# Combine after the experts: who weights the first gathered row, and when GpSimd starts its next loads

## The chip, the cores and the metric

The kernel runs on 1 core of one Trainium2 chip. Its metric is the time on the device of one execution in microseconds (us); where several executions are shown, their median counts. The core has TensorE (PE, matmuls; its weight loads are shown as PEld), VectorE (DVE), ScalarE (ACT), GpSimd (POOL) and SyncE (SP, which here only starts DMAs). The engines run their own instruction streams and meet at semaphores.

## The reference, cut to what matters

Two transformer-like blocks on one sequence of 1024 tokens with 1024 channels, in fp32. The first block ends with a mixture of experts: each token picks one group and in it its two best experts, and adds their outputs, weighted, to the state `h`:

```python
e_weight = jax.nn.softmax(e_val, axis=-1) * g_weight
...
act = jax.nn.silu(gate) * up * combine[:, :, None].astype(x.dtype)
out = jnp.einsum('nef,efd->nd', act, w_down)
...
h = h + hierarchical_moe(rms_norm(h, norm_ffn_g[layer]), ...)
return rms_norm(h, norm_final_g)
```

The second block normalises that state again, multiplies it by `w_in_2`, and runs three mixers (GLA, S5 and RG-LRU), of which S5 has the constants that this text calls S5's loads. Its output is projected, added to the state, and goes through a convolutional feed-forward network.

## The kernel before, in words

State and activations lie transposed in SBUF: `hT` holds the state `h` as 128 partitions by 8 channel groups by 1024 tokens (4 MB). The experts work on tokens that were scattered into slots by expert; ACT stores their results as 31 blocks of 128 slots in device memory (`y_slots`, L1899). The order of the work on each engine is the order in which the code issues it; there is no scheduler. The place of the change lies between the last expert block and the first matmul of the second block.

**Gather.** GpSimd issues 16 indirect DMAs (L982). For each tile t of 128 tokens there are two: the rows of every token's first choice go to `YG[2t]`, those of its second choice to `YG[2t+1]`, each 128x1024 fp32. Both raise `y_gathered[t]` by 16.

**Combine.** For each of the 8 tiles (I call the steps by these names from here on):

- *weight*: DVE multiplies the first rows by `w1` of the token (L2717, in place).
- *blend*: DVE multiplies the second rows by `w2` and adds the weighted first rows (L2718); this raises `ysum_added`.
- *turn*: PE transposes the sum, 8 transposes into a PSUM bank (L1461).
- *add*: DVE adds the bank to the 128 columns of `hT` that belong to the tile (L2724); this raises `ysum_ready`.
- *square*: ACT squares these columns (L1912) into one of two tiles.
- *sums*: PE multiplies the squares by two vectors of gains, 16 matmul records (L1467), and ACT copies the two rows of sums out (L1916).

DVE's program order is weight 0, blend 0, weight 1, blend 1, add 0, weight 2, blend 2, add 1, and so on: a tile's add stands behind the blend of the tile after it. PE's order is turn 0, turn 1, sums 0, turn 2, sums 1. ACT's is square 0, square 1, row 0, square 2, row 1.

**The norm and the projection.** When all sums are there, PE turns them (L1473), DVE and ACT form two roots, and PE spreads them over the partitions (L1479). DVE then makes the 8 normalised groups (L2756), ACT rounds each (L1921), and DVE forms the rest that the rounding left (L2763) and writes it over `hT`. PE's projection by `w_in_2` takes these in turn (L1117 to L1120); its first product starts with the first rest.

**Parking the state.** Since the rests are written over `hT`, SyncE stores `hT` to device memory first (`h_keep`, 4 MB, L806), as soon as the eighth add is done. DVE waits for its landing after the first L2756:

```python
if k == 0:
    dve.wait_ge(parked, PARKED + 16)
```

**S5's loads.** Behind the gathers GpSimd waits for the same eighth add (L985) and then issues `s5_b` (1 MB, L986), `s5_c` (0.25 MB, L987) and two turn tables of 1 MB (L990), and splits a small matrix (L997, L999). DVE waits for `s5_b` and `s5_c` (`s5_loaded`, L2766) before L2770, behind the last L2763; the turn tables are first read by L2835.

Of the kernel before, what the change touches and what calls it, by code (L numbers as in the profile page):

```python
# [10 lines left out]
NT = D // P  # L11
HALF = 512
DH = 64
NH = 16
# [77 lines left out]
def build(nc, xT, params, w_in, w_out, w_moe, w_in2, w_out2, w_up, w_down, dil_strip, na_strip, s5_b, s5_c, zeros, out):  # L92
    f32, i32, u32 = mybir.dt.float32, mybir.dt.int32, mybir.dt.uint32
    ALU, ACT, AX = mybir.AluOpType, mybir.ActivationFunctionType, mybir.AxisListType
# [10 lines left out]
    with ctx:  # L105
# [3 lines left out]
        def sem(name):  # L109
            return ctx.enter_context(nc.semaphore(name))  # L110
# [61 lines left out]
        def mat(name, c=0, n=P):  # L172
# [21 lines left out]
        y_gathered = [sem(f"y_gathered{i}") for i in range(NT)]  # L194
        routed, xtm_ready = sem("routed"), sem("xtm_ready")
        xT_ready, up_ready, hT_ready, y_ready, ysum_ready = (
            sem("xT_ready"), sem("up_ready"), sem("hT_ready"), sem("y_ready"), sem("ysum_ready"))
# [12 lines left out]
        merge_diff, merge_exp, weights_ready, merged = sem("merge_diff"), sem("merge_exp"), sem("weights_ready"), sem("merged")  # L210
        parked, vt2_ready, low_split = sem("parked"), sem("vt2_ready"), sem("low_split")
# [40 lines left out]
        PARKED = 32 * (U_OUT2 - U_IN2)  # L252
# [51 lines left out]
        def done(n):  # L304

            return n + 1 - sum((c["use"] < n) + (c["root_use"] is not None and c["root_use"] < n) for c in norms)
# [72 lines left out]
        def bank(n):  # L379

            return bank_of[n] if n in bank_of else (n + 2) % SLOTS if n >= P_OUT else n % SLOTS
# [251 lines left out]
        def R(name):  # L633
            a, n = RV[name]
            return routing[:, a:a + n]
# [10 lines left out]
        YG = [Wp[13 + i] for i in range(2 * NT)]  # L646
# [2 lines left out]
        TROW = Wp[4][0:2, :]  # L649
        gain_sums = small[:, 0:2, :]  # L650
        both_gains = small[:, 2, :]
        tsums = small[:, 4:6, :]
        troots = small[:, 6:8, :]

# [200 lines left out]
        def _(pool):  # L855
# [55 lines left out]
            for h in range(NH):  # L911
# [6 lines left out]
                if h == 2:  # L918
                    pool.wait_ge(qk_scaled, 16)
                    pool.wait_ge(vT_ready, 8)  # L920
                    a, b = MCOLS["low"], MCOLS["gkup"]
# [58 lines left out]
            for tt in range(NT):  # L980
                for r, name in enumerate(("p1i", "p2i")):
                    pool.indirect_dma_start(YG[2 * tt + r], None, y_slots,  # L982
                                            bass.IndirectOffsetOnAxis(ap=R(name)[:, tt:tt + 1].bitcast(u32), axis=0),
                                            bounds_check=NBLK * P - 1, oob_is_err=True).then_inc(y_gathered[tt], 16)
            pool.wait_ge(ysum_ready, NT)  # L985
            pool.dma_start(W[:, 10:12, :], s5_b).then_inc(s5_loaded, 16)  # L986
            pool.dma_start(Wp[18][:, 0:512], s5_c).then_inc(s5_loaded, 16)  # L987

# [695 lines left out]
        def _(act):  # L1684
# [183 lines left out]
            for tt in range(NT):  # L1868
                act.wait_ge(mm_done, done(P_XTM + tt))
                act.activation(Wp[tt], PS[bank(P_XTM + tt)][:, :], ACT.Copy,  # L1870
                               scale=std[:, n_ffn["index"] % 4, tt:tt + 1]).then_inc(xtm_ready, 1)
# [32 lines left out]
                        stage(t - lag)  # L1904

            act.activation(root_of_eps[:, 2 * NT - 1:2 * NT], epsc[:], ACT.Sqrt)
            for t in range(NT + 1):
                if t < NT:
                    act.wait_ge(ysum_ready, t + 1)
                    if t >= 2:  # L1910
                        act.wait_ge(mm_done, done(P_TSUM[t - 2]))
                    act.activation(TSQ[t % 2].rearrange("p (k n) -> p k n", n=P), hT[:, :, t * P:(t + 1) * P],  # L1912
                                   ACT.Square).then_inc(tsq_ready, 1)
                if t >= 1:
                    act.wait_ge(mm_done, done(P_TSUM[t - 1]))
                    act.activation(TROW[:, (t - 1) * P:t * P], PS[bank(P_TSUM[t - 1])][0:2, 0:P], ACT.Copy).then_inc(tsum_taken, 1)  # L1916
# [278 lines left out]
        def _(dve):  # L2195
            links = [0]

            def link(ins):
                links[0] += 1
                ins.then_inc(dve_link, 1)  # L2200
                dve.wait_ge(dve_link, links[0])
# [58 lines left out]
            def tmp():  # L2260
                return small[:, free.pop(0), :]
# [48 lines left out]
            dt, a, b = tmp(), tmp(), tmp()  # L2310
# [402 lines left out]

            def ysum(t):
                a, b = YG[2 * t], YG[2 * t + 1]
                dve.wait_ge(y_gathered[t], 32)
                link(dve.tensor_scalar(a, a, R("w1")[:, t:t + 1], None, ALU.mult))  # L2717
                dve.scalar_tensor_tensor(out=b, in0=b, scalar=R("w2")[:, t:t + 1], in1=a, op0=ALU.mult,  # L2718
                                         op1=ALU.add).then_inc(ysum_added, 1)

# [6 lines left out]
            for t in range(NT + 1):  # L2727
                if t < NT:
                    ysum(t)
                if t >= 1:  # L2730
                    ysum_to_h(t - 1)
# [504 lines left out]
```

## Time and profile before

| | us |
|---|---|
| median of 3 runs (2275.1 to 2276.54) | 2276.37 |
| the profiled execution, its own time | 2275.51 |
| the profiled execution, its span | 2273.4 |
| PE busy in the span | 2101.2 (92%) |
| DVE busy | 1246.2 (55%) |
| ACT busy | 686.8 (30%) |
| POOL busy | 1133.8 (50%) |

The times of the page and of all rows count from the start of the span. The profile has one core; PE is busy nearly all the time, so a place where it stands idle is where another engine's chain can matter. The combine is one such place. A row's duration is the time of the instruction; what stands in brackets behind it is how long the engine was idle before and who ended that.

### The profile page before, as it was taken

What the parts mean: (1) busy time and instruction counts of PE and PEld (TensorE: products, weight loads), DVE (VectorE), ACT (ScalarE), POOL (GpSimd) and SP (SyncE); (2) the same over time, 40 slices, a digit from 0 to 9 for tenths busy, and PEclk for the clock granted to TensorE, in tenths of its full rate; (3) what the DMA queues carried; (4) which work ended last, traced back from release to release, by engine and by line L of the source; (5) the groups of instructions that cost most, each with busy time, mean ns of one, the idle gap of its engine ahead of it and who ended that gap; (6) DMA issues with size and microseconds to landing.
All of it is one profiled execution on the core that took longest, in us unless ns stands there. A gap on an engine that the chain in (4) does not pass through costs nothing.

```text
span 2273.4 us, 27040 instructions
## 1 busy us (share of the span) xinstructions
PE 2101.2 (92%) x9864; PEld 1649.2 (73%) x9864; DVE 1246.2 (55%) x1976; ACT 686.8 (30%) x1168; POOL 1133.8 (50%) x727
## 2 busy tenths in 40 slices
PE   7999999987967999996898998999799999999997
PEld 5888889986844666664674566688688888878886
DVE  7999335664241222225787866746777777730112
ACT  4110067666221111112310023221444444423221
POOL 4543346751747668003027750333588788725442
PEclk9999989989988999998999998999899999999999
DMA  6553165654466788217323201313133233295742
GB/s 251 204 213 121 47 169 160 179 165 186 148 239 251 285 308 315 103 73 283 119 75 110 105 25 37 130 38 121 65 113 114 108 111 111 102 343 186 260 133 69
DMA packets 110952, 350.95 MB, mean 154 GB/s; under 512 B 27065, under 2 KB 27321, under 8 KB 102905
## 3 DMA queue, kind: packets, MB, share of 16 engines
q1 hardware_dynamic: 63592, 226.09, 28.3%
q10 hardware_dynamic: 39680, 84.55, 10.4%
q0 software_dynamic: 7552, 38.60, 4.6%
q8 instruction: 82, 1.34, 0.2%
q14 instruction: 46, 0.37, 0.0%
HBM read 248.99 MB, written 108.07 MB: 157 GB/s over the span
## 4 chain that ended last, share of the span: by engine, by line
PE 59%; DVE 10%; issue 3%; POOL 3%; DMA 3%; ACT 2%; SPq 0%; DVEq 0%; ACTq 0%; POOLq 0%
PE ps L1150 5%; PE ps L1152 5%; PE ps L1151 5%; PE ps L1446 4%; PE ps L1180 3%; PE ps L1182 3%; PE ps L1181 3%; PE ps L1135 3%; PE ps L1137 3%; PE ps L1139 3%; PE ps L1430 2%; PE ps L1424 2%; PE ps L1426 2%; PE ps L1425 2%; PE ps L1346 1%
## 5 line engine op out<-in xcount | busy, mean ns | idle before, releaser
L1032 POOL TENSOR_TENSOR work_part<-ring,work_part 128x512 fp32r<-128x512 f32 x148 | 195.4, 1329 | 143.0 <-ACT work_part L2092 141.4
L1135 PE MATMUL ps<-work_part 128*128 128x512 f32 x832 | 262.1, 396 | 1.7 <-DVE work L2915 1.7
L1139 PE MATMUL ps<-work_part 128*128 128x512 f32 x832 | 256.7, 390 | 0.0
L869 POOL CAST work_part<-ring 128x1024 fp32r<-128x1024 f32 x44 | 49.3, 1120 | 286.1 <-PE ps L1139 168.6
L1137 PE MATMUL ps<-hT_part,work_part 128*128 128x512 f32 x608 | 187.9, 390 | 0.0
L1135 PEld LDWEIGHTS ps<-work_part 128*128 128x128 f32 x832 | 155.8, 188 | 39.4 <-issue 6.4
L1139 PEld LDWEIGHTS ps<-work_part 128*128 128x128 f32 x832 | 156.5, 188 | 32.8
L1150 PE MATMUL ps<-work_part 128*128 128x512 f32 x400 | 156.9, 392 | 12.9 <-ACT work L2124 11.1
L1032 POOL TENSOR_TENSOR work_part<-work,work_part 128x512 fp32r<-128x512 f32 x80 | 126.2, 1578 | 62.4 <-ACT work_part L2092 60.8
L1151 PE MATMUL ps<-work_part 128*128 128x512 f32 x400 | 156.6, 391 | 0.0
L1152 PE MATMUL ps<-work_part 128*128 128x512 f32 x400 | 156.5, 391 | 0.0
L2092 ACT ACTIVATE work_part<-ring 128x512 fp32r<-128x512 f32 x148 | 92.3, 630 | 179.9 <-PE ps L1182 72.3
L1180 PE MATMUL ps<-work_part 128*128 128x512 f32 x352 | 138.9, 394 | 7.1 <-POOL work_part L1032 6.3
L1181 PE MATMUL ps<-work_part 128*128 128x512 f32 x352 | 138.0, 392 | 0.0
L1182 PE MATMUL ps<-work_part 128*128 128x512 f32 x352 | 137.9, 392 | 0.0
L1137 PEld LDWEIGHTS ps<-hT_part,work_part 128*128 128x128 f32 x608 | 114.4, 188 | 24.1
L873 POOL TENSOR_TENSOR work_part<-ring,work_part 128x1024 fp32r<-128x1024 f32 x44 | 122.3, 2779 | 9.5 <-PE ps L1644 6.1
L961 POOL TENSOR_TENSOR experts_lo<-pages,experts_hi 128x1024 fp32r<-128x1024 f32 x48 | 114.5, 2386 | 11.9 <-DMA pages<-w_moe 8.5
L1446 PE MATMUL ps<-pages,work 128*128 x248 | 111.6, 592 | 1.6 <-DVE work L2695 1.6
L1346 PE MATMUL ps<-work,hT 128*128 128x64 f32 x864 | 107.4, 277 | 4.6 <-ACT hT L1799 4.6
L3084 DVE TENSOR_TENSOR hT<-ps,hT 128x512 f32<-128x512 f32 x16 | 11.1, 692 | 182.7 <-PE ps L1182 182.7
L1346 PEld LDWEIGHTS ps<-work,hT 128*128 128x128 f32 x864 | 105.2, 198 | 5.5 <-issue 3.0
(438 smaller groups left out, 4789.7 us busy)
## 6 DMA issues: line engine op xcount, KB each, us to landing
pages<-w_moe SPq DMA_DIRECT2D x15, 2048.0 KB, 10.9
ring<-w_up_units SPq DMA_DIRECT2D x44, 512.0 KB, 3.7
f_parts<-work_part ACTq DMA_DIRECT2D x44, 512.0 KB, 3.7
ring<-w_down_units SPq DMA_DIRECT2D x88, 256.0 KB, 3.0
work_part<-f_parts SPq DMA_DIRECT2D x88, 256.0 KB, 4.9
w_parts<-work_part SPq DMA_DIRECT2D x36, 512.0 KB, 3.6
work_part<-w_parts SPq DMA_DIRECT2D x36, 512.0 KB, 4.1
x_slots<-zeros ACTq DMA_DIRECT2D x31, 512.0 KB, 4.2
```

Source lines behind the costliest of these rows:

```text
L1032: pool.tensor_tensor(lo, src, hi.bitcast(f32), ALU.subtract).then_inc(wlo_ready, 1)
L1135: pe.matmul(ps[:, c], whi[:, w], hi[k][:, c], start=(k == 0), stop=False)
L1137: pe.matmul(ps[:, c], whi[:, w], lo[k][:, c], start=False, stop=False)
L1139: mm = pe.matmul(ps[:, c], wlo[:, w], hi[k][:, c], start=False, stop=(k == len(hi) - 1))
L1150: pe.matmul(ps, hi[:, w], xhi, start=(k == 0), stop=False)
L1151: pe.matmul(ps, hi[:, w], xlo, start=False, stop=False)
L1152: mm = pe.matmul(ps, lo[:, w], xhi, start=False, stop=(k == 3))
L1180: pe.matmul(ps, hi[:, w], xhi, start=(k == 0), stop=False)
L1181: pe.matmul(ps, hi[:, w], xlo, start=False, stop=False)
L1182: return pe.matmul(ps, lo[:, w], xhi, start=False, stop=(k == FF - 1))
L1346: mm = pe.matmul(ps[:, s_ * DH:(s_ + 1) * DH], PT[u % 2][:, c:c + P], v, start=(n == 0), stop=(n == len(values) - 1))
L1446: mm = pe.matmul(ps[:, half * HALF:(half + 1) * HALF], HAT[b % 2][:, f * P:(f + 1) * P], xw[:, bass.ds(pages[b] + 4 * S + f * S + half * H ...
```

## The change

ACT takes over the weighting: a new helper multiplies the first rows of a tile by `w1` in an `activation` with a scale for each partition. Two calls stand ahead of the loop over tiles, and one for tile t+2 behind the square of tile t. DVE drops its weight step, and the blend waits for ACT's count instead (`y_scaled`, which is the semaphore `merge_exp` used once more, so the order below shows it by that name). In GpSimd's stream the wait ahead of S5's loads is for the landing of `h_keep` in device memory instead of for the eighth add.

```diff
+        y_scaled, Y_SCALED = merge_exp, NH // 2
...
-            pool.wait_ge(ysum_ready, NT)
+            pool.wait_ge(parked, PARKED + 16)
             pool.dma_start(W[:, 10:12, :], s5_b).then_inc(s5_loaded, 16)
             pool.dma_start(Wp[18][:, 0:512], s5_c).then_inc(s5_loaded, 16)
...
+            def scale_first(t):
+
+                act.wait_ge(y_gathered[t], 32)
+                act.activation(YG[2 * t], YG[2 * t], ACT.Copy, scale=R("w1")[:, t:t + 1]).then_inc(y_scaled, 1)
+
+            scale_first(0)
+            scale_first(1)
             for t in range(NT + 1):
                 if t < NT:
                     act.wait_ge(ysum_ready, t + 1)
@@
                     act.activation(TSQ[t % 2].rearrange("p (k n) -> p k n", n=P), hT[:, :, t * P:(t + 1) * P],
                                    ACT.Square).then_inc(tsq_ready, 1)
+                    if t + 2 < NT:
+                        scale_first(t + 2)
...
             def ysum(t):
                 a, b = YG[2 * t], YG[2 * t + 1]
-                dve.wait_ge(y_gathered[t], 32)
-                link(dve.tensor_scalar(a, a, R("w1")[:, t:t + 1], None, ALU.mult))
+                dve.wait_ge(y_scaled, Y_SCALED + t + 1)
                 dve.scalar_tensor_tensor(out=b, in0=b, scalar=R("w2")[:, t:t + 1], in1=a, op0=ALU.mult,
                                          op1=ALU.add).then_inc(ysum_added, 1)
```

The program's order on ACT at the start of the combine, before (L1912 is the square, L1916 a row of sums):

```order
L1912 ACTIVATE work<-hT 128x1024 [waits ysum_ready] x2
L1916 ACTIVATE work<-ps2 2x128 [waits mm_done]
L1912 ACTIVATE work<-hT 128x1024 [waits mm_done,ysum_ready]
L1916 ACTIVATE work<-ps0 2x128 [waits mm_done]
L1912 ACTIVATE work<-hT 128x1024 [waits mm_done,ysum_ready]
```

The same stretch of ACT in the changed kernel, where L1912 is the new weight step, L1921 the square and L1927 the row of sums:

```order
L1912 ACTIVATE work<-work 128x1024 [waits y_gathered0]
L1912 ACTIVATE work<-work 128x1024 [waits y_gathered1]
L1921 ACTIVATE work<-hT 128x1024 [waits ysum_ready]
L1912 ACTIVATE work<-work 128x1024 [waits y_gathered2]
L1921 ACTIVATE work<-hT 128x1024 [waits ysum_ready]
L1912 ACTIVATE work<-work 128x1024 [waits y_gathered3]
L1927 ACTIVATE work<-ps2 2x128 [waits mm_done]
L1921 ACTIVATE work<-hT 128x1024 [waits mm_done,ysum_ready]
L1912 ACTIVATE work<-work 128x1024 [waits y_gathered4]
```

The weight steps of tiles 2 to 7 each stand behind the square of the tile two before, and the square waits for that tile's add.

DVE in the same stretch, before (L2717 weight, L2718 blend, L2724 add):

```order
L2717 TENSOR_SCALAR work<-work 128x1024 [waits y_gathered1]
L2718 SCALAR_TENSOR_TENSOR work<-work 128x1024 [waits dve_link]
L2724 TENSOR_TENSOR hT<-ps0,hT 128x8x128 [waits mm_done]
L2717 TENSOR_SCALAR work<-work 128x1024 [waits y_gathered2]
L2718 SCALAR_TENSOR_TENSOR work<-work 128x1024 [waits dve_link]
L2724 TENSOR_TENSOR hT<-ps1,hT 128x8x128 [waits mm_done]
```

And in the changed kernel (L2728 blend, L2734 add):

```order
L2728 SCALAR_TENSOR_TENSOR work<-work 128x1024 [waits merge_exp] x2
L2734 TENSOR_TENSOR hT<-ps0,hT 128x8x128 [waits mm_done]
L2728 SCALAR_TENSOR_TENSOR work<-work 128x1024 [waits merge_exp]
L2734 TENSOR_TENSOR hT<-ps1,hT 128x8x128 [waits mm_done]
L2728 SCALAR_TENSOR_TENSOR work<-work 128x1024 [waits merge_exp]
L2734 TENSOR_TENSOR hT<-ps3,hT 128x8x128 [waits mm_done]
```

The weight steps are gone from DVE. What stays is the order of the others: the add of a tile still stands behind the blend of the next one, and that blend now waits for ACT.

## Rows read from the trace of the kernel before

**Rows 1.** Chain of waits, 1039 to 1084 us: start us, us, what the end hung on

```profile
1062.34 1.28 DVE work L2718
1063.63 1.15 DVE hT L2724
...
1070.13 13.90 DMA h_keep<-hT
```

**Rows 2.** Timeline, first tiles: start us, us, engine line op xcount [idle before <-releaser]

```profile
1039.61 1.01 POOL L982 DMA_INDIRECT work<-y_slots,work  x1 [0.30 <-issue]
...
1045.96 0.75 DVE L2717 TENSOR_SCALAR work<-work 128x1024 f32<-128x1024 f32 x1 [0.91 <-DMA work<-y_slots,work]
...
1047.95 1.22 DVE L2724 TENSOR_TENSOR hT<-ps,hT 128x1024 f32<-128x1024 f32 x1
...
1048.09 1.97 PE L1461 MATMUL ps<-cst,work 128*128 128x128 f32 x8 [1.00 <-DVE work L2718]
...
1050.31 2.81 PE L1467 MATMUL ps<-work,small 128*2 128x128 f32 x16 [0.26 <-ACT work L1912]
```

**Rows 3.** Timeline, one tile in the steady part

```profile
1052.20 0.74 DVE L2717 TENSOR_SCALAR work<-work 128x1024 f32<-128x1024 f32 x1
1052.33 1.49 POOL L982 DMA_INDIRECT work<-y_slots,work  x1 [0.30 <-issue]
1052.98 1.29 DVE L2718 SCALAR_TENSOR_TENSOR work<-work 128x1024 f32<-128x1024 f32 x1
...
1054.19 1.23 DVE L2724 TENSOR_TENSOR hT<-ps,hT 128x1024 f32<-128x1024 f32 x1
...
1057.26 1.02 POOL L982 DMA_INDIRECT work<-y_slots,work  x1 [0.30 <-issue]
```

**Rows 4.** Timeline of ACT at 573 us, a square followed by a scaled copy

```profile
573.06 1.06 ACT L1860 ACTIVATE work<-hT 128x1024 f32<-128x1024 f32 x1 [6.71 <-DVE hT L2562]
574.03 1.14 ACT L1861 ACTIVATE work<-hT,cst 128x1024 f32<-128x1024 f32 x1
```

**Rows 5.** Timeline, the end of the combine up to the projection

```profile
1066.66 1.22 DVE L2724 TENSOR_TENSOR hT<-ps,hT 128x1024 f32<-128x1024 f32 x1
...
1067.75 1.09 PE L1461 MATMUL ps<-cst,work 128*128 128x128 f32 x8
1067.91 1.06 ACT L1912 ACTIVATE work<-hT 128x1024 f32<-128x1024 f32 x1 [1.90 <-DVE hT L2724]
...
1068.88 1.22 DVE L2724 TENSOR_TENSOR hT<-ps,hT 128x1024 f32<-128x1024 f32 x1 [1.00 <-PE ps L1461]
...
1069.02 1.91 PE L1467 MATMUL ps<-work,small 128*2 128x128 f32 x16 [0.18 <-ACT work L1912]
...
1071.79 1.36 PE L1467 MATMUL ps<-work,small 128*2 128x128 f32 x11
...
1079.91 1.28 DVE L2756 SCALAR_TENSOR_TENSOR work<-hT,small,ps 128x1024 f32<-128x1024 f32 x1 [3.77 <-PE ps L1479]
...
1084.06 1.28 DVE L2756 SCALAR_TENSOR_TENSOR work<-hT,small,ps 128x1024 f32<-128x1024 f32 x1 [2.87 <-DMA h_keep<-hT]
...
1101.64 0.28 DVE L2770 TENSOR_SCALAR work<-work,s5p 128x128 f32<-128x128 f32 x1
```

**Rows 6.** DMA issues of 1070 to 1092 us: KB each, median us to landing

```profile
h_keep<-hT SPq DMA_DIRECT2D x1, 4096.0 KB, 13.9
...
work<-s_b POOLq DMA_DIRECT2D x1, 1024.0 KB, 14.6
```

**Rows 7.** DMA issues of 1564 to 1577 us

```profile
h_keep<-hT SPq DMA_DIRECT2D x1, 4096.0 KB, 12.1
```

**Rows 8.** Windows: us, busy us and (xcount) of each engine, PEclk (granted), DMA share, GB/s

```profile
1052.50:1054.00 1.50, 1.50 (x14) 1.11 (x11) 1.47 (x2) 1.03 (x2) 1.32 (x1) 1.00 1.03 382
...
1076.50:1078.00 1.50, 1.50 (x2) 0.53 (x2) 0.00 (x0) 0.00 (x0) 0.00 (x0) 0.50 0.99 426
...
1096.00:1106.00 10.00, 10.00 (x46) 8.29 (x45) 9.90 (x26) 2.13 (x2) 0.00 (x0) 1.00 0.00 0
```

## The prediction

> **What bounds the kernel now.** I read the page's busy times first: PE works 92% of the span, so only places where it waits for a chain on other engines can give or cost time. The chain of waits names this one: through the combine it runs over DVE's blends and adds, and ends in the landing of `h_keep` [rows 1]. In the window from 1096 on PE is busy without a gap again [rows 8]. So whatever moves the start of the projection moves the end of the kernel by as much, and nothing behind it takes the shift up.
>
> In the timeline I looked for the pace of a tile. A steady tile takes DVE a weight, a blend and an add, started at 1052.20, 1052.98 and 1054.19 [rows 3]. The first add starts at 1047.95 [rows 2] and the seventh at 1066.66 [rows 5]: 18.71 for six tiles, 3.12 each, which is what the three take in turn. ACT's square of 1.06 runs beside them and had been idle 1.90 before it [rows 5]. DVE is the bound of this stage, and ACT looks free.
>
> The end: the eighth add ends at 1068.88 + 1.22 = 1070.10 [rows 5]. Two paths leave it. Square, sums and roots lead to the first L2756, which runs 1079.91 to 1081.19 [rows 5]. The store of `h_keep` starts at 1070.13 and takes 13.90 [rows 1], so the second L2756, which could have started at about 1081.1, starts at 1084.06 after 2.87 of idle [rows 5]. The store decides, by 2.9.
>
> **The combine with ACT in it.** DVE loses eight weight steps, 0.74 each [rows 3]. If that were all, the pace would be blend and add. But the order rows show a ring: weight t+2 stands behind square t on ACT, square t waits for add t, add t+1 stands behind blend t+2 on DVE, and blend t+2 waits for weight t+2. Nothing of it can run beside the rest, and one turn of the ring is one tile:
>
> - the add, 1.22, and 0.03 from its end (1066.66 + 1.22 = 1067.88) to the square's start at 1067.91 [rows 5];
> - from the square's start to the weight's, 0.97: I take a square with a scaled copy of the same size behind it, 573.06 to 574.03 [rows 4];
> - the weight itself, 1.14 [rows 4], and 0.03 to DVE, taken like the way back;
> - from the blend's start to the add's, 1.21 (1052.98 to 1054.19) [rows 3].
>
> The sum is 4.60 a tile against 3.12. The row of sums on ACT lies in the time in which ACT waits for DVE. The turns on PE (1.97 at first, 1.09 later) are made one blend ahead of the add that needs them [rows 2, 5].
>
> The Trainium skill (ScalarE: Activation LUTs, Rules for kernel authors) speaks against the move: a multiply belongs on VectorE. Its section on what an ACTIVATE costs gives 186 ns and 0.833 ns per element, 93 ns more for a scale per partition, and 93 ns of overlap between neighbours; for 1024 elements that is an estimate of 1.13 and a distance of 0.95. The trace agrees (1.14 and 0.97). By the dearer instruction alone the kernel would lose only 0.4, in the first tile; the ring is what the rule does not tell.
>
> The start: the second pair of rows is there at 1045.96 [rows 2]. Weight 1 runs to 1047.10, blend 1 starts at 1047.13, add 0 at 1048.34, 0.39 later than before. Six turns of 4.60 are 27.60, so the seventh add starts at 1075.94 instead of 1066.66 (+9.28). The gathers don't bind: their last is issued at 1057.26 [rows 3] and lands some 6.4 later, as 1039.61 to 1045.96 shows [rows 2], long before tile 7 is asked for.
>
> **The tail.** Blend 7 starts 1.21 ahead of the seventh add, at 1074.73, and ends 1.29 later; its turn takes 1.09 and a handoff and ends near 1077.16. The eighth add then runs 1077.20 to 1078.42 (+8.3; before it waited 1.00 for PE, which is saved). Square 6 ends at 1078.25, and the last two sums of 1.91 each follow back to back [rows 5], to about 1082.1, where before they ended at 1071.79 + 1.36 = 1073.15: +8.95. So the first L2756 ends at about 1090.1.
>
> **`h_keep` and S5's loads.** The store starts at 1078.45. Before, 3.25 MB of S5's loads ran beside its 4 MB, and it took 13.9 [rows 6]. Now they start only when it has landed. The nearest row for a store with little beside it is the later one of the same size, 12.1 [rows 7] (two loads of 0.5 MB were beside it, so it may be a little less). It lands at 1090.55, and the second L2756 starts at 1090.57 instead of 1084.06: **+6.5**. The bounds: however fast it lands, the first L2756 ends at 1090.1, +6.0; with the old 13.9 it lands at 1092.35, +8.3. I take 12.1, since its cause, the missing company, is what the change makes. The change of GpSimd's wait is thus worth 1.8, and the combine costs the rest.
>
> For this DMA the Trainium skill (Trainium Kernel Development and Optimization, Key Constraints) says that DMAs of all queues run on the same 16 engines and interleave. The rows agree: 13.9 in company, 12.1 with little. Were the queues independent, the store would take 13.9 with or without the wait, and the sum would be +8.3.
>
> What stands behind GpSimd's new wait: `s5_b`, `s5_c`, two turn tables and the small split. `s5_b` took 14.6 in the company of `h_keep` [rows 6]. From 1090.9, with 0.6 for the second issue, even that ends at 1106.1; DVE asks at 1101.64 + 6.5 = 1108.1 [rows 5]. They will land sooner, being alone. The turn tables and the split are needed tens of us later. Cost nothing, with 2 to 6 us of cover.
>
> **Sum.** +0.39 at the first add, six times 4.60 - 3.12 = +8.89, -0.96 at the eighth add: it ends 8.32 later. The store then takes 1.8 less: +6.5. On the profiled execution's own 2275.5 that makes 2282.0. That execution lies 0.9 under the median of 2276.37, and the forecast is for a median: **2282.9**.
>
> **The rivals.**
>
> *ACT keeps ahead, and the combine gets faster.* If the ring did not close (weight t+2 done before add t asks), DVE would be left with blend and add, 2.4, and the gathers would set the pace. GpSimd's gather takes 1.49 where it meets a weight step and 1.01 with 0.30 between else [rows 2, 3]. Without weights a pair takes 2.62, the last gather starts at 1039.61 + 6 x 2.62 = 1055.33, and lands at 1061.7. Weight, blend, turn and add (1.14, 1.29, 1.1, 1.22, handoffs 0.15) end at 1066.6; `h_keep` lands at 1078.7, and the second L2756 starts 5.3 earlier: 2271.1. The Trainium skill (SBUF - State Buffer, the "DVE blocks DMA" trap) states that while VectorE holds the shared port pair GpSimd can't write descriptors; rows 3 agree (1.49 against 1.01). It decides if ACT's weight of t+2 could start ahead of add t. The order rows speak against it: ACT issues in order. 0.04.
>
> *TensorE stays slow in the combine.* Its granted clock is 1.00 (2.4 GHz) in the steady part and 0.50 (1.2 GHz) at 1076.5, with little to do since its last sums ended at 1073.15 [rows 5, 8]. In the ring it works 3.0 of 4.6, with gaps of at most some 1.1. At the low clock a turn takes 1.97 and sums 2.81 [rows 2]: 4.98 with the gaps, over 4.60, so +2.3 in six tiles and +1.8 in the last two sums. On the +6.0 of the path that no longer waits for the store that is +10.1: 2286.5. For it speaks that PE is less busy than now; against it that the gaps are short and that at the low clock it would be busy without a gap, which is when the clock rose before. 0.06.
>
> *Part of the shift is taken up later*, at a wait that had 2 us or more of slack against this chain: 2280.5. PE's full windows behind 1096 speak against it [rows 8]. 0.08.
>
> *The forecast*, with the store between its bounds and each handoff within 0.05: 2282 to 2285. 0.82.
>
> A measurement of this kernel tells 0.2% (4.6 us) from no change: "same" is 2271.8 to 2280.9. Slower: 0.82 + 0.06 = 0.88. Same: 0.08. Faster: 0.04. The range 2280.8 to 2286.6 leaves out the faster case and most of the absorbed one.
>
> **What would show it.** In the changed profile: eight scaled copies on ACT of 1.14; adds 4.6 apart, each square 0.03 behind its add, each blend 0.03 behind a weight; DVE idle some 2.2 per tile with ACT as the releaser. The eighth add ends near 1078.4. `h_keep` lands in about 12 and holds the second L2756 for under 1 us, to 1090.6. The first S5 load is issued at 1090.9, and L2770 has no wait ahead of it. Gathers all take about 1.0. Adds under 3.1 apart would prove the ring wrong; adds near 5.0 with a granted clock of 0.50 the second rival; a wait ahead of L2770 would show a price that I set at nothing.

## The result, and the profile after

| | before | changed |
|---|---|---|
| median of 8 runs, us | 2276.45 (2273.03 to 2282.49) | 2283.84 (2278.54 to 2288.43) |
| span of the profiled execution | 2273.4 | 2282.0 |
| first gather starts | 1035.57 | 1038.69 |
| eighth add ends | 1070.10 | 1081.27 |
| second normalising step starts | 1084.06 | 1092.82 |
| from there to the end of the span | 1189.3 | 1189.2 |

The ratio is estimated at 1.0025, with a 95% interval of 1.0014 to 1.0037 (the quotient of the two medians is 1.0032). That is 3.2 to 8.4 us slower; the forecast was 6.5. Executions of one kernel lie 10 us and more apart, so the study leans on a stretch of the trace that this scatter hardly reaches (two profiles of the same kernel differ in it by 0.1 to 0.3): from the start of the first gather to the start of the second normalising step (L2756 before), below called **the stretch**. It was 48.49 and is 1092.82 - 1038.69 = 54.13: +5.6. The other 3.1 of the spans' 8.6 lie ahead of the first gather, where nothing was edited. Over all profiles of this study the first gather starts anywhere between 1032.7 and 1044.4.

The page of the changed kernel, busy times:

```profile
PE 2105.2 (92%) x9864; PEld 1652.0 (72%) x9864; DVE 1242.3 (54%) x1968; ACT 695.4 (30%) x1176; POOL 1138.6 (50%) x727
```

DVE has 8 instructions less and ACT 8 more, as meant. The timeline of the changed kernel shows two turns of the ring (L1912 weight, L1921 square, L1462 turn, L1468 sums, L2728 blend, L2734 add):

```profile
1065.04 1.22 DVE L2734 TENSOR_TENSOR hT<-ps,hT 128x1024 f32<-128x1024 f32 x1
1065.18 1.10 PE L1462 MATMUL ps<-cst,work 128*128 128x128 f32 x8 [0.45 <-DVE work L2728]
1066.29 1.06 ACT L1921 ACTIVATE work<-hT 128x1024 f32<-128x1024 f32 x1 [2.33 <-DVE hT L2734]
1067.25 1.13 ACT L1912 ACTIVATE work<-work 128x1024 f32<-128x1024 f32 x1
1067.40 1.91 PE L1468 MATMUL ps<-work,small 128*2 128x128 f32 x16 [1.12 <-ACT work L1921]
...
1068.42 1.28 DVE L2728 SCALAR_TENSOR_TENSOR work<-work 128x1024 f32<-128x1024 f32 x1 [2.16 <-ACT work L1912]
1069.62 1.22 DVE L2734 TENSOR_TENSOR hT<-ps,hT 128x1024 f32<-128x1024 f32 x1
```

Follow it: the add takes 1.22; 0.03 after its end the square starts, 0.96 later the weight, 1.17 later the blend, 1.20 later the next add. That is 4.58 from add to add, where [rows 3] had 3.12. Each of the three engines stands idle in the turn (DVE and ACT once, PE ahead of turn and sums), and each time for one of the others; no engine is the bound, the ring is.

What each waited for, in the changed kernel's waits from 1040 to 1100 (engine, line <- what ended the wait: us in total, times, longest):

```profile
POOL work L987 <- DMA h_keep<-hT: 31.3, 1, 31.3
DVE work L2728 <- ACT work L1912: 26.4, 8, 11.2
ACT work L1921 <- DVE hT L2734: 16.6, 7, 2.5
```

DVE, which had not waited for ACT in the combine at all, waits for it ahead of all eight blends. The end of the combine, in the changed kernel's timeline, against [rows 5]:

```profile
1078.78 2.49 DVE L2734 TENSOR_TENSOR hT<-ps,hT 128x1024 f32<-128x1024 f32 x2
...
1081.30 0.32 SPq L807 DMA_DIRECT2D h_keep<-hT  x1
...
1091.62 2.47 DVE L2766 SCALAR_TENSOR_TENSOR work<-hT,small,ps 128x1024 f32<-128x1024 f32 x2 [3.85 <-PE ps L1480]
1092.68 0.59 POOL L987 DMA_DIRECT2D work<-s_b  x1 [31.26 <-DMA h_keep<-hT]
```

The two first normalising steps now run back to back (2.47 for the pair, the second of 1.27 ending at 1094.09): the stall of 2.87 for the store is gone. The DMA issues of 1064 to 1106 us in the changed kernel (KB, median us to landing), against [rows 6]:

```profile
h_keep<-hT SPq DMA_DIRECT2D x1, 4096.0 KB, 11.1
work<-s_turns POOLq DMA_DIRECT2D x2, 1024.0 KB, 9.3
work<-s_b POOLq DMA_DIRECT2D x1, 1024.0 KB, 5.3
```

The store took 13.9 and takes 11.1, and S5's matrices land in 5.3 instead of 14.6. So the change holds a loss and a gain, and the runs below part them.

### The profile page after: what moved, and what is told of

Its sections match the earlier page's. It is cut to its first block, busy times and chain, and to the rows that moved or that the text cites. A ratio compares the mean times of both kernels' runs of the same rounds, so it can differ in the third digit from the quotient of the medians.

```text
span 2282.0 us, 27040 instructions
## 1 busy us (share of the span) xinstructions
PE 2105.2 (92%) x9864; PEld 1652.0 (72%) x9864; DVE 1242.3 (54%) x1968; ACT 695.4 (30%) x1176; POOL 1138.6 (50%) x727
## 3 DMA queue, kind: packets, MB, share of 16 engines
q8 instruction: 82, 1.34, 0.2%
## 4 chain that ended last, share of the span: by engine, by line
PE 58%; DVE 10%; POOL 4%; issue 3%; ACT 3%; DMA 2%; SPq 0%; DVEq 0%; ACTq 0%; POOLq 0%
PE ps L1151 5%; PE ps L1153 5%; PE ps L1152 5%; PE ps L1447 4%; PE ps L1181 3%; PE ps L1183 3%; PE ps L1182 3%; PE ps L1136 3%; PE ps L1138 3%; PE ps L1140 3%; PE ps L1431 2%; PE ps L1425 2%; PE ps L1427 2%; PE ps L1426 2%; PE ps L1118 1%
## 5 line engine op out<-in xcount | busy, mean ns | idle before, releaser
L1151 PE MATMUL ps<-work_part 128*128 128x512 f32 x400 | 157.0, 393 | 12.9 <-ACT work L2135 11.1
L1033 POOL TENSOR_TENSOR work_part<-work,work_part 128x512 fp32r<-128x512 f32 x80 | 127.5, 1594 | 61.4 <-ACT work_part L2103 59.7
L3094 DVE TENSOR_TENSOR hT<-ps,hT 128x512 f32<-128x512 f32 x16 | 11.1, 691 | 182.5 <-PE ps L1183 182.5
```

The source lines that it names most:

```text
L1033: pool.tensor_tensor(lo, src, hi.bitcast(f32), ALU.subtract).then_inc(wlo_ready, 1)
L1151: pe.matmul(ps, hi[:, w], xhi, start=(k == 0), stop=False)
```

## The experiments

The theory is the prediction's: moving the weights closes a ring over ACT and DVE that costs about 8, and GpSimd's wait gives a part of it back (1.8 in the prediction; the changed kernel's trace, with the store at 11.1, had raised that to 2 to 3). The rivals are that the two edits do not add up so, that something other than the ring makes the adds late, or that the open form has another bound. All numbers of the stretch are from the first gather to the second normalising step of each profile.

### The control: the kernel before, once more

No edit.

> The kernel before, unchanged, as a control: the start of the first gather was 1035.57 in its profile and 1038.70 in the changed kernel's, though nothing ahead of it was edited. If that is drift of an execution, this profile may start anywhere from 1034 to 1040 while the measure stays 48.5; if it comes from the change, it starts at 1035.6 again.

Its first gather starts at 1033.57, its stretch is 1082.18 - 1033.57 = 48.6. The time ratio is 0.9993 (0.9977 to 1.0009). The start of the combine drifts between executions (here it came 2.0 earlier with nothing edited), so the 3.1 us ahead of it need not come from the change. The stretch repeats to 0.1.

What lies behind the stretch drifts too. From the second normalising step to the end of the span this profile has 2276.6 - 1082.18 = 1194.4, against 1189.3 in the first profile of the same kernel.

### The weights alone

```diff
-            pool.wait_ge(parked, PARKED + 16)
+            pool.wait_ge(ysum_ready, NT)
             pool.dma_start(W[:, 10:12, :], s5_b).then_inc(s5_loaded, 16)
```

> The changed kernel with GpSimd's wait put back to the eighth add, so only the weights have moved to ACT. I measure in the trace from the first gather's start to the second of the eight normalising steps (48.49 before, 54.1 changed), which leaves out what happens ahead of the combine. Theory (the ring costs 8, the store's company 2 to 3): adds 4.58 apart, the store of the state back at 13.9 and the last to arrive, 56.5 to 57 on that measure, and +8 us against the kernel before. Rival (the two edits are independent of each other, and GpSimd's wait alone is worth nothing): 54.1 and +5.7 us.

The timeline of this kernel at the normalising steps:

```profile
1085.92 1.28 DVE L2766 SCALAR_TENSOR_TENSOR work<-hT,small,ps 128x1024 f32<-128x1024 f32 x1 [3.95 <-PE ps L1480]
1089.39 1.28 DVE L2766 SCALAR_TENSOR_TENSOR work<-hT,small,ps 128x1024 f32<-128x1024 f32 x1 [2.19 <-DMA h_keep<-hT]
```

The store is back at 13.9 and stalls the second step by 2.19. Adds are 4.58 apart. The stretch is 1089.39 - 1032.68 = 56.71, 8.1 to 8.2 above the kernel before. The ratio in time is 1.0020 (1.0006 to 1.0035), slower, but too wide to be told from the changed kernel's 1.0025: here only the trace parts the two. In time it is +1.4 to +8.0 us, with 4.6 in the middle, so the forecast of +8 is met by the stretch and not by the time. The trace bears the theory out, and rules the rival's 54.1 out.

### GpSimd's wait alone, twice

```diff
-            pool.wait_ge(ysum_ready, NT)
+            pool.wait_ge(parked, PARKED + 16)
             pool.dma_start(W[:, 10:12, :], s5_b).then_inc(s5_loaded, 16)
```

on the kernel before, with the weights on DVE.

> The kernel before with GpSimd's wait for the landed state only; the weights stay on DVE. Theory: the store lands in 11.1 instead of 13.9 and no longer holds the second normalising step, so the measure falls from 48.49 to about 45.5 and the time by 2.9 us. S5's loads land in 5.3 and hold nothing. Rival (the later loads turn up as a wait of DVE for S5's constants, which here come 2.9 us earlier on DVE's side): measure 45.5 but the time unchanged, with an idle stretch ahead of the first S5 step.

> The kernel before with GpSimd's wait alone, once more, since its time (0.9982) and its trace (2.3 less on the measure, 0.1% of the time) do not agree well: executions in that call lay between 2270 and 2290. Theory: measure 45.6 to 46.2, time 2 to 3 us below the kernel before. Rival: the time is within 0.1% and the first ratio was luck.

The store landed in 11.1 both times, and the second step waited 0.85 and 0.23 for it. The stretches are 46.2 and 45.9, 2.3 to 2.7 below the kernel before; no S5 load shows among DVE's waits. The ratios are 0.9982 (0.9966 to 0.9998) and 0.9983 (0.9968 to 0.9997). So the doubt about the first ratio is answered, it repeats; that it is nearer 4 us than 2.5 stays within its interval. The wait is a gain by itself.

With the run before, the edits add up: +8.1 - 2.5 = +5.6. That is not a matter of course, since different paths end last: with the wait alone the store still holds the second step a little, and in the changed kernel the sums do.

### The ring opened: the weight ahead of the square

The same instructions as in the changed kernel, with the weight of tile t+2 moved in ACT's order:

```diff
             for t in range(NT + 1):
+                if t + 2 < NT:
+                    scale_first(t + 2)
                 if t < NT:
                     act.wait_ge(ysum_ready, t + 1)
...
-                    if t + 2 < NT:
-                        scale_first(t + 2)
```

> The changed kernel with ACT's weight of tile t+2 ahead of the square of tile t instead of behind it: the same instructions, the ring open. Theory: adds 2.5 to 2.7 apart (DVE needs 2.44, the gathers 2.62), measure about 42, time 6 us below the kernel before. Rival (GpSimd's gathers take 1.66 where they straddle two DVE steps back to back, as three of them did in the changed kernel): gathers set the pace at about 3.3 a tile, adds 3.1 to 3.3 apart, measure about 46, time 2.5 us below. If the ring is not what costs, adds stay 4.6 apart.

The stretch falls from 54.1 to 1083.02 - 1036.09 = 46.9, and the ratio is 0.9973 (0.9958 to 0.9988). One line's place makes 7.2 us of the stretch, and the ring is what cost. (Against the kernel before, the stretch is 1.6 to 1.7 shorter; the ratio says 2.7 to 9.6 us. What makes up the rest was not found.) But neither forecast of the new pace was right. From the third on, adds come 2.87 apart, and the gathers are not what they wait for; but for the first of 1.07 these take 1.00 to 1.11. DVE in this kernel's timeline:

```profile
1048.09 1.22 DVE L2734 TENSOR_TENSOR hT<-ps,hT 128x1024 f32<-128x1024 f32 x1
...
1052.01 1.22 DVE L2734 TENSOR_TENSOR hT<-ps,hT 128x1024 f32<-128x1024 f32 x1
1053.36 1.28 DVE L2728 SCALAR_TENSOR_TENSOR work<-work 128x1024 f32<-128x1024 f32 x1
1056.34 1.23 DVE L2734 TENSOR_TENSOR hT<-ps,hT 128x1024 f32<-128x1024 f32 x1 [1.70 <-PE ps L1462]
1057.48 1.28 DVE L2728 SCALAR_TENSOR_TENSOR work<-work 128x1024 f32<-128x1024 f32 x1
1059.21 1.23 DVE L2734 TENSOR_TENSOR hT<-ps,hT 128x1024 f32<-128x1024 f32 x1 [0.45 <-PE ps L1462]
```

and PE in the same kernel:

```profile
1051.77 3.50 PE L1468 MATMUL ps<-work,small 128*2 128x128 f32 x16 [1.57 <-ACT work L1923]
1055.20 1.10 PE L1462 MATMUL ps<-cst,work 128*128 128x128 f32 x8
...
1058.08 1.10 PE L1462 MATMUL ps<-cst,work 128*128 128x128 f32 x8
1059.10 1.91 PE L1468 MATMUL ps<-work,small 128*2 128x128 f32 x16
1060.94 1.10 PE L1462 MATMUL ps<-cst,work 128*128 128x128 f32 x8
```

Turn and sums follow each other without a gap, 1060.94 - 1058.08 = 2.86 a tile, which is the adds' distance: TensorE is the bound. DVE's 3.12 of before had hidden a second bound 0.25 behind it. At the start it is worse. The second add comes 3.92 after the first, because ACT's weight of tile 2 had to wait for its rows, and the third comes 4.33 after the second, with DVE waiting 1.70 for PE. ACT in the same kernel:

```profile
1049.63 1.15 ACT L1912 ACTIVATE work<-work 128x1024 f32<-128x1024 f32 x1 [2.77 <-DMA work<-y_slots,work]
1050.68 1.04 ACT L1923 ACTIVATE work<-hT 128x1024 f32<-128x1024 f32 x1
```

The first add had ended at 1049.31, but its square now stands behind the weight of tile 2 and starts at 1050.68. So the first sums start late, 15.68 after the first gather against 14.30 and 14.49 with the wait alone, and the turn that the third add needs stands behind them. They take 3.50, since the granted clock rose only at their end; that is no difference, for with the wait alone they took 3.57 and 3.29.

This form, with eight instructions less on DVE, has a stretch 0.7 to 1.0 longer than the kernel that got GpSimd's wait alone (46.2 and 45.9). The adds say where. The second and third distance sum to 8.25 here against 7.23 and 6.72 there, 1.0 to 1.5 more. The next four are 2.87 instead of 3.12, 1.0 less. The last is 2.86 instead of 2.22, 0.6 more, because there the eighth add had no weight or blend ahead of it and only waited for its turn. In time the ratios, 0.9973 against 0.9982 and 0.9983, can't be told apart.

### TensorE's clock kept up

The open form, with transposes of the identity that are written over by the real ones. First 94 ahead of the first turn, then also 18 between the first turn and the second:

```diff
                 if t < NT:
-                    pe.wait_ge(ysum_added, t + 1)
                     ps = slot(P_YSUM[t])
+                    for k in range((94, 18)[t] if t < 2 else 0):
+                        pe.transpose(ps[:, (k % NT) * P:(k % NT + 1) * P], ident, ident)
+                    pe.wait_ge(ysum_added, t + 1)
```

> The kernel with the weight ahead of the square, and 94 transposes of the identity on TensorE in the idle stretch between the last expert block and the first turn; they are written over by the first turn. With the ring open, adds came 3.92 and 4.33 apart at first and 2.87 from then on, with DVE waiting for turns. Theory (TensorE is the bound of the open form: turn and sums are 4.78 at the granted clock of 0.50 and 2.9 at 1.00): the clock stays at 1.00, the second and third distance fall to 3.2 and 2.9, and the measure from first gather to second normalising step falls from 46.9 to 44.7. Rival (the gathers' arrival sets the first distances): no change, 46.9.

PE in the kernel with the 94 alone (start, us), and then its windows (busy us of PE, PEld, DVE, ACT, POOL; granted clock; DMA share; GB/s):

```profile
1031.63 10.51 PE L1462 MATMUL ps<-cst 128*128 128x128 f32 x94 [1.59 <-DVE small L2725]
1044.05 1.10 PE L1465 MATMUL ps<-cst,work 128*128 128x128 f32 x8 [1.90 <-DVE work L2731]
1048.35 1.94 PE L1465 MATMUL ps<-cst,work 128*128 128x128 f32 x8 [3.21 <-DVE work L2731]
1050.48 2.57 PE L1471 MATMUL ps<-work,small 128*2 128x128 f32 x16 [0.19 <-ACT work L1926]
```

```profile
1039.00:1042.00 3.00, 3.00 (x29) 2.91 (x27) 0.00 (x0) 0.48 (x1) 2.39 (x3) 1.00 0.98 322
1042.00:1045.00 3.00, 1.10 (x10) 0.86 (x8) 1.28 (x1) 0.67 (x1) 2.56 (x2) 1.00 0.93 274
1045.00:1048.00 3.00, 0.14 (x2) 0.00 (x0) 1.08 (x1) 1.15 (x1) 2.22 (x3) 0.51 1.02 408
```

The first turn ran at the high clock (1.10), from 1044.05 to 1045.15. The clock was 1.00 up to 1045.00 and has a mean of 0.51 from there to 1048.00, so it fell to 0.50 as this turn ended, at the start of the idle 3.21 and not in the course of it. The second turn took 1.94 again. The stretch is 45.9, half of the forecast gain; the ratio is 0.9989 (0.9977 to 1.0001). The next expectation reads the fall as the work of the 3.21:

> The clock-kept kernel with 18 more transposes between the first turn and the second, where TensorE stood idle for 3.2 us and the granted clock fell back to 0.50. Theory: the clock stays at 1.00 through the combine, turn 1 and sums 0 take 1.1 and 1.91 instead of 1.94 and 2.57, the third add comes 1.2 to 1.5 earlier, and the measure is about 44.5 instead of 45.8. Rival (the third gather's landing sets the third add): measure 45.5 to 45.8.

Now all turns take 1.10, the sums 1.91, and the distances of the adds are 2.90, 2.74 and then 2.87. In ACT's timeline the first weights wait for the gathers:

```profile
1057.10 1.15 ACT L1914 ACTIVATE work<-work 128x1024 f32<-128x1024 f32 x1 [1.75 <-DMA work<-y_slots,work]
...
1059.63 1.15 ACT L1914 ACTIVATE work<-work 128x1024 f32<-128x1024 f32 x1 [0.43 <-DMA work<-y_slots,work]
```

The granted clock is 1.00 in all windows from 1037 to 1082. The stretch is 1088.92 - 1044.36 = 44.56, as forecast, 3.9 to 4.1 below the kernel before. The ratio is 0.9980 (0.9965 to 0.9995): faster than both kernels of this study. In time it can't be told from the wait alone (0.9983) or the open form (0.9973); by the stretch it is the best.

Not all of the gain over the open form is the clock's. Counted from the first gather, the second add comes at 15.92 in the open form, 15.73 with the 94 and 15.13 here; it hangs each time on the landing of the third pair of rows (ACT's weight of tile 2 waited for it). The third add follows 4.33, 3.45 and 2.74 later, and from there to the second normalising step all three take 26.7. So of 2.37 the clock is worth 1.59, which is the sums' 3.50 - 1.91, and 0.79 is an earlier landing that one profile of each kernel can't tell from scatter. The forecast for this run (third add 1.2 to 1.5 earlier than with the 94 alone) was met with such help: it came 1.31 earlier, 0.60 of it by the landing.

### A part of the company

```diff
-            pool.wait_ge(parked, PARKED + 16)
+            pool.wait_ge(ysum_ready, NT)
             pool.dma_start(W[:, 10:12, :], s5_b).then_inc(s5_loaded, 16)
             pool.dma_start(Wp[18][:, 0:512], s5_c).then_inc(s5_loaded, 16)
+            pool.wait_ge(parked, PARKED + 16)
```

> The changed kernel with S5's matrices (1.25 MB) loaded at the eighth add as before, and only the turn tables (2 MB) behind the landed state. It asks what the store's 2.8 us of company are made of. Theory (what is issued beside it shares the engines byte for byte until it lands): 1.25 MB are enough to bring the store from 11.1 to 13.9 or so, it is again what ends last, and the measure is 56.5, as with the first run. Rival (the delay goes with all that waits in the queues): landing 12.2, measure 54.8.

The DMA issues of this kernel:

```profile
h_keep<-hT SPq DMA_DIRECT2D x1, 4096.0 KB, 13.7
work<-s_turns POOLq DMA_DIRECT2D x2, 1024.0 KB, 6.7
work<-s_b POOLq DMA_DIRECT2D x1, 1024.0 KB, 14.4
```

1.25 MB beside the store delay it by 2.6, 3.25 MB by 2.8. The stretch is 56.35 and the ratio 1.0032 (1.0018 to 1.0045). That is the theory's figure, and the rival's 12.2 and 54.8 are out. So nearly all of the delay comes from what was issued first, and only holding back the matrices as well takes it away.

### The ring made longer

The changed kernel with a second square, read by nobody, between square and weight:

```diff
                     if t + 2 < NT:
+                        act.activation(Wp[7].rearrange("p (k n) -> p k n", n=P), hT[:, :, t * P:(t + 1) * P], ACT.Square)
                         scale_first(t + 2)
```

> The changed kernel with the square of tiles 0 to 5 made a second time into a tile that nothing reads, behind the first and ahead of the weight: 0.97 more in each turn of the ring. Theory (the ring is closed): adds 5.55 apart instead of 4.58, the measure 54.1 + 6 x 0.97 = 59.9. Rival (ACT has room beside the ring, DVE is what is late): adds stay 4.58 apart.

ACT in this kernel, one tile:

```profile
1061.10 1.06 ACT L1921 ACTIVATE work<-hT 128x1024 f32<-128x1024 f32 x1 [2.33 <-DVE hT L2735]
1062.06 1.04 ACT L1924 ACTIVATE work<-hT 128x1024 f32<-128x1024 f32 x1
1063.01 1.13 ACT L1912 ACTIVATE work<-work 128x1024 f32<-128x1024 f32 x1
```

The extra square adds 0.95 to each turn, adds are 5.53 apart, and the stretch is 59.7. ACT still shows 2.33 of idle time in each turn, as without it: idle time on an engine of a ring is no room. The ratio is 1.0039 (1.0023 to 1.0054).

## Why the prediction was right, and where its numbers were off

The direction, the size and the mechanism held. By its steps:

- **The ring.** 4.60 a tile forecast, 4.58 measured. The weight takes 1.13 (forecast 1.14), the square's start to the weight's 0.96 (0.97). Shown by the run that opens it (-7.2) and the one that lengthens it (+5.5).
- **The start.** The first add was to come 0.39 later; from the first gather it comes at 12.61 instead of 12.38, +0.23.
- **The eighth add** was to end 8.3 later; from the first gather it is 42.58 against 34.53, +8.05.
- **The store** is the term that was mis-sized. I took 12.1 from a store that had 1 MB of loads beside it [rows 7]; with no load issued beside it it takes 11.1, in all seven profiles in which both S5 loads wait for it. So in the changed kernel it does not hold the second step at all, and the path over the sums ends last: the stretch grew by 5.6, below even the +6.0 that I had called its floor. The missing 0.4 are the first add, the 0.02 a tile, and a tail 0.1 shorter. GpSimd's wait, forecast at 1.8, is worth 56.71 - 54.13 = 2.6.
- **S5's loads cost nothing**, as forecast: they land in 5.3 and 9.3, and DVE waits for none of them ahead of L2770.
- **TensorE stays slow in the combine**: it did not. The granted clock was 0.72 in the window from 1055.5 and 1.00 in those from 1058.5 to 1085.5, and the turns took 1.10 from the third on. The last two sums took 3.66 together. This rival's own sum was too low: the 2.81 for sums "at the low clock" [rows 2] were not at the low clock throughout. In the kernel before the granted clock is 0.50 up to 1052.0, 0.82 from there to 1052.5 and 1.00 after that, so it rose in the midst of these sums; the sums that ran at 0.50 nearly to their end took 3.50 and 3.57.
- **Part of the shift is taken up later**: 1189.3 and 1189.2 from the second step to the end say no, though one pair is weak evidence where the kernel before alone has 1189.3 and 1194.4. Over all eleven profiles the time behind the stretch is 1188.1 to 1189.3 in eight and 1193.7 to 1194.4 in three, and the longest stretch (59.7) has 1188.1: it does not shrink by what the stretch grows.
- **The faster rival** was right in what it takes to open the ring and wrong in what it would give. Its sum had blend, add and gathers in it, but not PE, which needs 2.87 a tile and some 5.5 at the low clock (1.97 and 3.50). The gathers did as it said: in the open form the last one started 19.8 after the first (forecast 19.76). The numbers for PE stood in [rows 2, 5]; I had used them for the slow rival only.
- **"Gathers all take about 1.0"** was wrong: three of sixteen took 1.66 to 1.69. It rested on reading the weight as the only step that holds a gather; the blend does too (below).

That the median moved by 7.4 where the stretch moved by 5.6 is within the scatter of executions; its interval starts at 3.2. So it is luck that the median of 2283.84 lies within 1 us of the forecast 2282.9: by the trace the change costs 0.9 less than the 6.5 forecast.

## What to carry to other kernels

Before moving a step to an engine that looks idle, write down the order of all engines for one tile and look for a ring: if the moved step stands behind work that itself waits for the step's consumer, one pass around the ring is the pace, however idle each engine looks. Issue the step ahead of that wait, and here the same instructions cost 7 us less. The new order has a price of its own: the step may now hold up what stands behind it while it waits for its data. Then ask what is the next bound at each level of TensorE's clock before hoping for the whole gain. And when a store decides when its source may be overwritten, keep bulk loads that are not needed soon behind its landing.

## What the runs showed of the hardware

- A 4 MB store took 11.1 with no load issued beside it, 13.7 with 1.25 MB issued just behind it on another engine's queue, and 13.9 with 3.25 MB. The small loads paid most: 1 MB took 14.4 to 14.6 in its company and 5.0 to 5.3 after its landing.
- GpSimd's gathers are stretched by more than DVE's weights. These are the gathers of the changed kernel, which has no weight step on DVE:

```profile
1053.87 1.00 POOL L983 DMA_INDIRECT work<-y_slots,work  x1 [0.30 <-issue]
1055.17 1.66 POOL L983 DMA_INDIRECT work<-y_slots,work  x1 [0.30 <-issue]
1057.14 1.00 POOL L983 DMA_INDIRECT work<-y_slots,work  x1 [0.30 <-issue]
```

  The long one began while a blend ran (1054.67 to 1055.95) and ended at 1056.83, 0.88 after it. The add that followed at once is not needed for that. In the control DVE stood idle for 1.20 behind the blend:

```profile
1040.97 1.28 DVE L2718 SCALAR_TENSOR_TENSOR work<-work 128x1024 f32<-128x1024 f32 x1
1041.52 1.61 POOL L982 DMA_INDIRECT work<-y_slots,work  x1 [0.31 <-issue]
1043.46 0.75 DVE L2717 TENSOR_SCALAR work<-work 128x1024 f32<-128x1024 f32 x1 [1.20 <-DMA work<-y_slots,work]
```

  Again the gather ends 0.88 after the blend. In the eleven profiles 40 of 176 gathers took longer than 1.10. Of these 38 began inside a weight or a blend, and each ended 0.87 to 0.89 after the end of that instruction, the 1.49 of [rows 3] among them. The other two (1.34 and 1.23) began inside an add and ran into the weight behind it. A gather that began at most 0.09 after the start of a blend took 1.01 or less (1046.63, blend from 1046.57).
- With the granted clock at 0.50 a turn took 1.94 to 1.97, and 1.09 to 1.10 at 1.00. The first sums took 2.57 to 3.57, by how soon in them the clock rose (3.50 and 3.57 where it rose at their end, 2.57 and 2.81 where in their middle), and later sums 1.91 at 1.00.
- In the run with the 94 transposes alone the clock outlasted the 1.90 of idleness ahead of the first turn and fell as that turn of 1.10 ended. In the run with 18 more right behind the turn it did not fall there, nor in the 1.43 of idleness after the second turn. What decides it no run here shows.
